# Token halves at the ends of the residual sums in the first and third layer

### Which function is being tuned?

```python
# first block, layer l (the context the same with its own modulation, where it is kept)
px = (rmsnorm(x, norm1_g[l]) * (1.0 + sc1) + sh1) @ w_in[l] + b_in[l]
...
x = x + g1 * (y_x @ w_out[l])
x = x + g2 * swiglu(rmsnorm(x, norm2_g[l]) * (1.0 + sc2) + sh2, w_gu[l], w_down[l])
...
def rmsnorm(t, g):
    t32 = t.astype(jnp.float32)
    y = t32 * lax.rsqrt(jnp.mean(t32 * t32, axis=-1, keepdims=True) + EPS)
    return (y * g).astype(t.dtype)
```

### Which lines change?

At four places, the output product and the feed forward of layers 0 and 2 (the first and third layer), the last two of the 8 tiles are multiplied in token halves, X of both and then C of both. Adds, squares, sums of squares, mean and root go by halves too, and all 8 normed rows of X are made before those of C. The next product's first tiles follow that order (`first_halves`). At the two places where a mixer follows, the high and low parts of its first weights are made in the new function, and no longer in the last steps of `down`. The filler matmuls (`keep_busy`) after these places are gone. What else differs is where semaphores are counted.

```diff
+HALVED = (("out", 0), ("ffn", 0), ("out", 2), ("ffn", 2))
+LAST = (KD - 2, KD - 1)
+FIRST_X = ((0, 0), (0, 1), (0, 2), (0, 3), (1, 0), (0, 4), (1, 1), (0, 5), (1, 2), (0, 6), (1, 3), (0, 7)) + tuple((1, k) for k in range(4, KD))
...
+    def join_halves(place):
+
+        o = m.sq_sum[:, 0, :]
+        for k in range(1, KD - 1):
+            for n, (t, i) in enumerate(((X, k), (C, k + 2)) if k in LAST else ((slice(0, TOK), k),)):
+                pool.wait_ge(*m.squared.at(place, i))
+                if k > 1:
+                    pool.wait_ge(*m.square_joined.at(place, k - 2 + n))
+                pool.tensor_tensor(o[:, t], yT[:, 2, t] if k == 1 else o[:, t], yT[:, 2 + k % 4, t], ALU.add).then_inc(m.square_joined.sem, 1)
...
+    def add_half_squares(place, v):
+
+        t = (X, C)[v]
+        pe.wait_ge(*m.square_joined.at(place, KD - 3 + v))
+        if v:
+            pe.wait_ge(*m.root.at(place, 0))
+        mm(bank[7][:, t], m.mean_d[:, :], m.sq_sum[:, 0, t], True, False)
+        pe.wait_ge(*m.squared.at(place, KD - 1 + 2 * v))
+        mm(bank[7][:, t], m.mean_d[:, :], yT[:, 2 + (KD - 1) % 4, t], False, True).then_inc(m.square_added.sem, 1)
...
+    def first_halves(items, n, place, part, sums):
+
+        both = [n[j] == TOK for j in range(2)]
+        second = [(j, k) for j in range(2) for k in range(KD)]
+        if both[0] and not both[1]:
+            order = [(j, k, 0) for j, k in FIRST_X if j == 0 or k < KD // 2]
+            order += [(j, k, 1) for j, k in second if j == 0] + [(1, k, 0) for k in range(KD // 2, KD)]
+        else:
+            order = [(j, k, 0) for j, k in FIRST_X] + [(j, k, 1) for j, k in second if both[j]]
+        for j, k, v in order:
+            if v == 0 and k in (0, KD // 2):
+                weights(items[j], k // (KD // 2))
+            if (j, k, v) == (1, 0, 0):
+                pe.wait_ge(*sums_added(sums))
+            pe.wait_ge(*m.norm_high.at(part, KD * v + k))
+            hi, lo = m.parts(items[j])
+            x = (X, C)[v]
+            for t in range(2):
+                o, c = bank[place(j, t)][:, x], slice(t * P, (t + 1) * P)
+                mm(o, hi[:, k, c], h_high[:, k, x], k == 0, False)
+                mm(o, lo[:, k, c], h_high[:, k, x], False, False)
+            pe.wait_ge(*m.norm_low.at(part, KD * v + k))
+            for t in range(2):
+                i = mm(bank[place(j, t)][:, x], hi[:, k, t * P:(t + 1) * P], h_low[:, k, x], False, k == KD - 1)
+                if k == KD - 1 and v == int(both[j]):
+                    i.then_inc(m.tile_done.sem, 1)
+            if (j, k, v) == (1, 0, 0):
+                add_half_squares(sums, 1)
...
+    def last_halves(place, items, product):
+
+        part = ("out", place[1]) if place[0] == "out" else ("down", place[1], 1)
+        for v, t in enumerate((X, C)):
+            for n, e in enumerate(LAST):
+                pe.wait_ge(*m.added.at(part, 2 * (e - 4) + 1 if v == 0 else 2 * LAST[0] + n))
+                i = product(e, v, t)
+                if v:
+                    i.then_inc(m.tile_done.sem, 1)
+                    if n == 0:
+                        add_half_squares(place, 0)
+                else:
+                    i.then_inc(m.half_done.sem, 1)
...
+        elif ("ffn", L) in HALVED:
+            modulate("norm", "ffn", L)
...
+    def normed_halves(which, L, place, first, second, last):
+        part = (("mix", "ffn")[which], L)
+
+        def scaled(i):
+            v, k = divmod(i, KD)
+            t = (X, C)[v]
+            if k == 0:
+                dve.wait_ge(*m.root.at(place, 2 * v + 1))
+            elif k >= 2:
+                dve.wait_ge(*m.norm_low.at(part, i - 2))
+            muladd(m.t_[:, k % 2, t], xT[:, k, t], m.coef[:, which, v, k:k + 1], rs[:, t], ALU.mult, ALU.mult).then_inc(m.norm_t.sem, 1)
+
+        def low(i):
+            v, k = divmod(i, KD)
+            t = (X, C)[v]
+            dve.wait_ge(*m.norm_high.at(part, i))
+            muladd(m.h_low[:, k, t], m.t_[:, k % 2, t], m.mods[:, L, v, 24 * which + k:24 * which + k + 1],
+                   m.h_high[:, k, t].bitcast(F32), ALU.add, ALU.subtract).then_inc(m.norm_low.sem, 1)
+
+        def upper_half():
+            if which == 0:
+                low_weights(first, range(1))
+            dve.wait_ge(*(m.gains.end(L) if which else m.gains.at(L, 1)))
+            for k in range(KD):
+                scaled(k)
+                if k == 1 and which == 0:
+                    low_weights(first, range(1, 2))
+                if k:
+                    low(k - 1)
+                if k == 2:
+                    last()
+                    low_weights(second, range(1))
+                elif k == 4:
+                    low_weights(second, range(1, 2))
+            low(KD - 1)
+
+        def lower_half(rows):
+            for k in rows:
+                scaled(KD + k)
+                if k > rows[0]:
+                    low(KD + k - 1)
+            low(KD + rows[-1])
+
+        return upper_half, lower_half
+
+    def mix_halves(L):
+
+        def add_last():
+            dve.wait_ge(*m.tile_done.at(0, m.item[m.down[L - 1, 1][KD - 1]].last_tile))
+            add_half(("down", L - 1, 1), KD - 1, bank[(KD - 1) % 4], L - 1, 40, 1)
+        return normed_halves(0, L, m.halved(("mix", L)), m.proj[L][0], m.proj[L][1], add_last)
...
+        halved = m.halved(("mix", L))
+        if halved:
+            upper_half, lower_half = mix_halves(L)
+            upper_half()
+            lower_half(range(KD // 2))
+        else:
+            normed(0, L, TOK, "first" if L == 0 else ("ffn", 0), m.proj[L][1], halves=range(2) if L == 0 else range(1, 2))
         taps = conv_taps(L)
         for e in range(24):
             coming_weights(L, e)
+            if e == 0 and halved:
+                lower_half(range(KD // 2, KD))
...
+    def down_halves(L):
+
+        items = m.down[L, 1]
+        for f in LAST:
+            if f == LAST[0]:
+                next_weights(items[f])
+            dve.wait_ge(*m.half_done.at(("ffn", L), f - LAST[0]))
+            add_half(("down", L, 1), f, bank[f % 4], L, 40, 0)
+            blocks = m.block_at["down", L, 1, LAST[0]]
+            for u in blocks[:len(blocks) // 2] if f == LAST[0] else blocks[len(blocks) // 2:]:
+                modulation_block(u)
+        dve.wait_ge(*m.tile_done.at(0, m.item[items[LAST[0]]].last_tile))
+        add_half(("down", L, 1), LAST[0], bank[LAST[0] % 4], L, 40, 1)
...
+    def rstd_half(place, v):
+
+        t = (X, C)[v]
+        act.wait_ge(*m.square_added.at(place, v))
+        F(rs[:, t], bank[7][:, t], ACT.Ln, bias=m.eps[:, :]).then_inc(m.root.sem, 1)
+        act.wait_ge(*m.root.at(place, 2 * v))
+        F(rs[:, t], rs[:, t], ACT.Exp, scale=-0.5).then_inc(m.root.sem, 1)
+
+    def square_half(place, k, v):
+
+        part = ("out", place[1]) if place[0] == "out" else ("down", place[1], 1)
+        t = (X, C)[v]
+        act.wait_ge(*m.added.at(part, 2 * LAST[0] + 2 * v + k - LAST[0]))
+        act.wait_ge(*m.square_joined.at(place, k - 5))
+        F(yT[:, 2 + k % 4, t], xT[:, k, t], ACT.Square).then_inc(m.squared.sem, 1)
...
+    def normed_halves(which, L, place, first, second, rows=KD):
+
+        part = (("mix", "ffn")[which], L)
+        for k in LAST:
+            square_half(place, k, 0)
+        if which == 0:
+            high_weights(first, range(1))
+            rstd_half(place, 0)
+            square_half(place, LAST[0], 1)
+            high_weights(first, range(1, 2))
+        else:
+            square_half(place, LAST[0], 1)
+            rstd_half(place, 0)
+        act.wait_ge(*m.biased.at(0, m.third_at(3 * L + 2 * which)))
+        for k in range(KD):
+            raised(part, k)
+            if k == 2:
+                high_weights(second, range(1))
+                square_half(place, LAST[1], 1)
+            elif k == 3:
+                high_weights(second, range(1, 2))
+        rstd_half(place, 1)
+        for k in range(rows):
+            raised(part, KD + k)
...
+        if halved:
+            normed_halves(0, L, halved, m.proj[L][0], m.proj[L][1], KD // 2)
+        else:
+            normed(0, L, TOK, m.proj[L][1], range(2) if L == 0 else range(1, 2))
+
+        def next_context():
             act.wait_ge(*m.norm_low.end(("mix", 1)))
             act.dma_start(xT[:, :, C], m.A["p_ctx_2"]).then_inc(m.context_in.sem, 16)
+
+        if L == 1 and not halved:
+            next_context()
         for e in range(24):
             if e < 8:
                 tile = U_T + e
                 f = ACT.Gelu_apprx_tanh if tile < CA_T else ACT.Identity if tile < CG_T else ACT.Sigmoid
                 projected_tile(L, e, f, big[:, tile, 0:n], n, bias=column(tab, B_SC + e))
                 coming_weights(L, e)
+                if e == 1 and halved:
```

More of the change, by code:

```diff
@@ L1109, in mixer_out @@
             first_mixed(L)
-        for e in range(4 if L < 2 else 0, KD):
+        halved = ("out", L) in HALVED
+        for e in range(4 if L < 2 else 0, LAST[0] if halved else KD):
```

(70 more changed lines are left out.)

76 lines of the change are left out of this document (60 added, 16 removed).

### What does the profiler show before the change?

How to read it: one execution, slowest core, us unless ns; L and a number is a source line. 1 busy time by engine, 2 the same in 40 slices (tenths; PEclk the granted TensorE clock), 3 DMA queues, 4 the chain that set the end, 5 groups by cost and what they waited for, 6 DMA issues and landing times.

```text
span 2104.8 us, 32728 instructions
## 1 busy us (share of the span) xinstructions
PE 2003.2 (95%) x12878; PEld 1684.4 (80%) x12878; DVE 1395.8 (66%) x2355; ACT 1044.7 (50%) x1948; POOL 424.4 (20%) x324
## 2 busy tenths in 40 slices
PE   6999999999999899999999999999999999989999
PEld 4776677988987777899976577798898776769999
DVE  4394647967987675655564665796897855566555
ACT  3444644542553645654455774453354355555443
POOL 1000415521541003100010331751252100000000
PEclk9999899999999999999999999999999999999999
DMA  9642512548448823556552102244732821114564
GB/s 339 221 143 77 181 61 70 191 118 278 148 146 284 276 80 134 187 180 202 148 193 100 61 21 80 101 156 145 260 101 69 267 80 60 61 60 149 171 206 116
DMA packets 276745, 311.65 MB, mean 148 GB/s; under 512 B 6128, under 2 KB 260208, under 8 KB 269424
## 3 DMA queue, kind: packets, MB, share of 16 engines
q1 hardware_dynamic: 271888, 304.90, 44.6%
q10 hardware_dynamic: 4704, 4.65, 0.7%
HBM read 308.48 MB, written 1.05 MB: 147 GB/s over the span
## 4 chain that ended last, share of the span: by engine, by line
PE 71%; DVE 15%; ACT 7%; POOL 3%; issue 2%; DMA 2%; ACTq 0%; DVEq 0%; POOLq 0%
PE bank L780 69%; DVE weights_low L1534 3%; PE bank L789 2%; ACT weights_high L2324 2%; DVE scratch L1526 1%; DVE weights_low L1915 1%; DMA modulation_slots<-p_modulation_rows 1%; DVE yT L1526 1%; DVE input_low L1526 1%; DVE modulation_slots L1560 1%; DMA parameter_columns<-p_columns 1%; DVE xT L1526 1%; DVE hidden_low L1929 1%; DVE big L1526 0%; ACT big L2857 0%
## 5 line engine op out<-in xcount | busy, mean ns | idle before, releaser
L780 PE MATMUL bank<-input_high,weights_high 128*128 128x256 f32 (+1 forms) x2336 | 748.6, 322 | 26.8 <-DVE scratch L1953 10.3
L780 PE MATMUL bank<-input_high,weights_low 128*128 128x256 f32 (+1 forms) x2336 | 735.0, 316 | 0.0
L780 PE MATMUL bank<-input_low,weights_high 128*128 128x256 f32 (+1 forms) x2336 | 714.5, 317 | 4.1 <-DVE input_low L1526 4.1
L1534 DVE TENSOR_TENSOR weights_low<-weight_slots,weights_high 128x1024 fp32r<-128x1024 f32 (+2 forms) x344 | 387.0, 1164 | 187.9 <-ACT weights_high L2324 187.6
L780 PEld LDWEIGHTS bank<-input_high,weights_high 128*128 128x128 f32 x2336 | 439.8, 188 | 84.1 <-issue 26.1
L780 PEld LDWEIGHTS bank<-input_low,weights_high 128*128 128x128 f32 x2336 | 433.8, 188 | 42.0 <-DVE input_low L1526 8.3
L780 PEld LDWEIGHTS bank<-input_high,weights_low 128*128 128x128 f32 x2336 | 439.6, 188 | 33.3
L2324 ACT ACTIVATE weights_high<-weight_slots 128x1024 fp32r<-128x1024 f32 (+2 forms) x348 | 314.3, 950 | 149.7 <-PE bank L780 136.4
L1915 DVE TENSOR_TENSOR weights_low<-weight_slots,weights_high 128x512 fp32r<-128x512 f32 x216 | 233.4, 1100 | 22.9 <-ACT weights_high L2602 21.3
L780 PE MATMUL bank<-hidden_high,weights_high 128*128 128x256 f32 (+1 forms) x704 | 238.5, 339 | 0.8 <-DVE weights_low L1534 0.6
L780 PE MATMUL bank<-hidden_low,weights_high 128*128 128x256 f32 (+1 forms) x704 | 237.4, 337 | 0.0
(11 more groups left out here) (278 smaller groups left out, 2773.0 us busy)
## 6 DMA issues: line engine op xcount, KB each, us to landing
weight_slots<-w_gu SPq DMA_DIRECT2D x44, 1024.0 KB, 5.4
weight_slots<-ffn_w_in SPq DMA_DIRECT2D x44, 1024.0 KB, 5.2
modulation_slots<-p_modulation_rows SPq DMA_DIRECT2D x64, 512.0 KB, 4.8
modulation_slots<-mod_w SPq DMA_DIRECT2D x32, 1024.0 KB, 5.8
modulation_slots<-w_mod SPq DMA_DIRECT2D x28, 1024.0 KB, 6.4
weight_slots<-w_in SPq DMA_DIRECT2D x24, 1024.0 KB, 7.9
weight_slots<-w_down SPq DMA_DIRECT2D x16, 768.0 KB, 5.5
weight_slots<-ffn_w_out SPq DMA_DIRECT2D x16, 768.0 KB, 5.8
```

What stands on the lines that cost most here:

```text
L780: return pe.matmul(o, w, r, start=start, stop=stop, skip_group_check=shared)
L1534: tt(m.w_low[:, g % 2, c], m.ring[:, g % SLOTS, c], m.w_high[:, g % 2, c].bitcast(F32), ALU.subtract).then_inc(m.low_made.sem, 1)
```

### How fast was the old version?

| what | value |
| --- | --- |
| time, median of 3 runs | 2105.09 us (2101.76 to 2106.65) |
| the profiled execution: its own time, and its span | 2106.22 us, 2104.8 us |
| TensorE (PE) busy | 2003.2 us, 95% of the span |
| VectorE (DVE), ScalarE (ACT), GpSimd (POOL) busy | 66%, 50%, 20% |
| granted TensorE clock | 0.989 of full speed over the span |
| chain that ended last: PE, DVE, ACT, POOL | 71%, 15%, 7%, 3% |
| one VectorE step on a half row (128x256), a group's mean | 479 ns |

### Did it help?

Change in run time: +0.42%.

Over 7 runs of each, the changed kernel took 2112.06 us (2109.21 to 2115.15) and the kernel before 2101.55 us (2099.75 to 2106.65). The ratio is 1.0042, with a 95% interval of 1.003 to 1.0054: slower by 0.42%, some 9 us, where 9.5 us less had been forecast. The ratio is worked out from all runs, so it is not quite the quotient of the two medians. The profiled execution of the changed kernel took 2112.06 us, with a span of 2110.6 us.

What follows compares the result with a forecast made beforehand. The prediction took TensorE, busy for 95% of the span and working in order, as the bound. Savings of 3 + 4.5 + 2 = 9.5 us from 2105 us gave 2095.5 us, range 2087.5 to 2102.5 us.

Steps and rivals of the forecast that it cites:

- TensorE's work stays: At the halved products: the halves keep every product, 256-wide matmuls following after 0.12 us and 512-wide ones after 0.23 us.
- way to slower: Both down boundaries: modulation blocks between VectorE's half adds delay first root and late first weights by 3 us; 2111 us; slower 0.06.
- forecast 4.5 us less: Before layer 1's mixer: tiles begin about 1 us earlier after an unchanged modulation transfer, and VectorE stops holding them, 3.5 us.
- VectorE stops holding them: Layer 1's mixer: its tiles need only the first token half, so making that first saves 3.5 us.
- forecast 2 us less: Before layer 3: the gap from 1673.91 to 1680.62 us closes, but VectorE paces the tiles with all 512 tokens wanted: 2 us.
- forecast 1.5 us less at each: Output products of layers 0 and 2: VectorE's operations start some 1.5 us earlier, saving 1.5 us each, 3 us in all.
- as many as before: VectorE's normed rows after the output products: still 32 operations of 0.4 us, starting some 1.5 us earlier.

### Why was the prediction wrong?

**The main cause.** The forecast was 9.5 us less; some 9 us more were measured. The kernel became slower because the halves need the last down tile's weights half a tile (3.5 us) earlier than before, and VectorE, which stands in modulation blocks just then, makes their low part at the old point. TensorE waited 2.97 us for them in layer 0 and 3.12 us in layer 2, and the half clock and a modulation transfer that started 1 us later followed in layer 0. With the halves at the output products alone the kernel was as fast as before (ratio 0.9999, 0.9985 to 1.0012); with those at the down products alone it was slower (1.0032, 1.0015 to 1.0049). With everything kept and only those weights made after one modulation block in place of three, the ratio fell from 1.0042 (1.003 to 1.0054) to 1.0008 (0.9996 to 1.002).

**The step that failed at the down products.** The prediction held that "TensorE's work stays", which was right as far as the traces tell (some 1965 and 1967 us by my estimate, without the fillers and the half clock), and looked only for what comes after the last tile: mean, root, rows. It never asked when the halves want the weights of the last tile. As its way to slower it named modulation blocks that delay the root "and the late first weights with it", 3 us at both places. The place and the engine were right. The victim was another, TensorE inside the down product: the wait that ended last there was for the last tile's low weights, not for the root. That 2111 us is near the measured 2112 us is luck, for it was 6 us more than the time it started from, and 9 us more were measured.

**Layer 1, forecast 4.5 us less, measured 3.2 us more.** The forecast let the modulation transfer stay and gave 1 us for the start and 3.5 us for rows that come in time. In the changed kernel these late low weights came on top, so this term is judged in the kernel that makes them early. There the mixer's fifth tile began 3.5 us before its old time. Two tiles later 0.8 us were left, for TensorE waited 1.3 and 2.6 us for the next low weights. The whole stretch up to layer 1's gates then took 131.3 us against 131.9 us before. In the old order TensorE waited 2.1 us for rows and 1.2 us for an activation of ScalarE; in the new one the rows are there and the weights are not. The context's rows and the weights' parts share ScalarE and VectorE, and moving the rows behind more tiles only moved the wait to the gates' weights (3.0 us). That the first tiles need only the first half was seen rightly. The step "VectorE stops holding them" failed: TensorE waited for VectorE's next item, the low weights, and VectorE had itself waited 2.61 and 2.10 us for their high parts, which ScalarE makes behind the context's rows.

**Layer 3, forecast 2 us less, measured 1.2 us more in the trace.** TensorE waited 3.1 us for the last down tile's weights, and then 2.2 us for the third normed row in the first tile, where VectorE does the next tile's low weights before the row's low part. With the weights early this stretch was 366.3 us against 366.6 us before, no 2 us less: the gap closed, and what closed it came back in waits of 2.2 and 0.5 us for VectorE's low parts of rows. Single executions differ there by about 4 us, so the split of this term is less sure than that of layer 1.

**The output products, forecast 1.5 us less at each, measured 0.5 us more.** It was right that TensorE's gap is not what counts there, but the token sums on GpSimd, which need the last normed row. The step that failed is that 32 operations of 0.4 us, "as many as before", need as long as before, so that a start some 1.5 us earlier is an end 1.5 us earlier. They started 4.8 us earlier (4.4 us in the two traces, and 0.4 us by which this one was late) and ended 0.5 us later, so they took 5.3 us longer. The timeline of VectorE shows on what. About 2.35 us (310.33 to 312.68 us) are an add of the context's half, a wait of 0.73 us for ScalarE's high part of some weights and the low part of these weights; before, that low part was made in the old gap, ahead of the rows. About 1.9 us are a slower pace: the pairs of a row's first step and a low part come every 0.91 us (for example 321.12, 322.03, 322.95 us) where the two interleaved halves came every 0.79 us, over 16 pairs. The low part follows the first step after 0.40 us, but the next first step follows after 0.51 us. By the code it waits for the low part of the row two before, whose scratch it takes, and with one half at a time that is VectorE's operation just before it; this reading was not tried by itself. The rest, about 1.1 us, are short waits for ScalarE's high parts and for the second root. Apart from that, pieces are not half price: on ScalarE the square of 512 columns took 0.63 us and that of 256 took 0.42 us. The Trainium skill, VectorE: DVE Perf Modes, section on the TRN2 errata, says that operations from SBUF pay a fixed extra latency per instruction, so that many small tiles pay it each time; these two durations agree.

**The half clock.** The prediction had no term for it. In the changed kernel the clock stood at about half behind four new waits of 2.1 to 3.3 us: two in the feed forwards of layers 0 and 2, one in layer 0's down product and one in layer 1's mixer. Fillers that nearly fitted the waits kept it whole behind the two waits for weights. The mixer's fifth and seventh tiles then came 1 us earlier, of the 3.1 us by which they were late at the seventh (1.5 us, if the 0.5 us by which the fillers overran is added). So at layer 1 the waits cost more than the clock.

For the whole kernel the share is open, and it may be large. The mean granted clock of the changed kernel's seven runs was 0.9864, and that of 29 runs of the kernel before 0.9896; times the span, 28.7 and 22.0 us were not granted. Among those 29 runs, each microsecond more of it went with 0.77 us more time, so I estimate some 5 of the 9 us for it. With the weights early, 27.0 us were not granted: most of what that kernel won back was not clock, and by the same estimate its halves would beat the kernel before by some 2 us if the clock stayed. No run had the halves, fitting fillers everywhere and a whole clock: the one with fitting fillers had a mean granted clock of 0.9856 and a ratio of 1.0047.

### What carries over to other kernels?

Splitting the last tiles of a product to hide what follows them moves a need forward as well: list every input of the reordered work (here the weights of the tile that now starts half a tile earlier) and the time at which the engine that makes it gets to it, and not only the outputs that come sooner. Where an engine off the critical path is busy two thirds of the time, a gap closed on TensorE can come back as a wait for the next item in that engine's queue, as it did here at three places, unless its work shrinks or is put in another order. A stage that starts another engine only after its last row gains nothing from early first rows: VectorE began the rows 4.8 us earlier here and ended them 0.5 us later. And look at the granted clock behind every new wait, for its cost is in no wait.

### What did the hardware show?

One filler, a 128x128 matmul with f32 operands, took 0.23 us: 22 of them stand in the trace as 44 matmul records over 5.07 us, and 12 as 24 records over 2.84 us. The 128x256 matmuls of the products, on fp32r operands, followed each other after 0.12 us. So the records of such a matmul have to be counted before it is used to fill a wait.

TensorE's clock fell to about half (0.54 from 314.5 to 318.2 us) behind a wait of only 2.13 us, while the old gap of 6 us, with 2.84 us of fillers in it, had left it whole (1.00 from 310 to 318 us). After a wait of about 3 us it fell in layer 0's down product (0.82 on average from 682.3 to 692 us) and stayed whole there (1.00 from 684.1 to 692 us) when 12 fillers stood in the wait. The same wait does not always bring it: in layer 2's down product the clock stayed whole behind 3.12 us (1.00 from 1664 to 1700 us) in the changed kernel, and with the halves at the down products alone it was 0.50 from 1665.1 to 1670 us, behind 3.24 us.
